# Gate and up products of the last half step in seven block products of halves

## The edit

In the last half step, hidden tiles 2 to 21 are taken in ten pairs. For the gate and for the up matrix of each pair, features are cut in two halves of 512, tokens in two halves of 256 and the pair in its two tiles, and the two by two blocks are multiplied by seven products instead of eight. A product has 4 blocks of features and so 12 matmuls of 256 columns. The first two hidden tiles are done as before, and the sums of token halves are made while they are. GpSimd makes the four sums of weight halves of each matrix; a weight quarter is rounded by ScalarE and subtracted by VectorE into one of six spots, four products ahead. Sums of products are built in three PSUM banks, by accumulation and by kept copies that VectorE adds. The gate uses ScalarE's Silu where it was a sigmoid and a product.

```diff
+QUARTERS, AHEAD = 6, 4
...
+        end, self.at = self.at, self.phase_base
+        self.lane(MAIN_LANE)
+        self.fast_x = [self.place(f"token_sums_{part}", [P, 4, KT // 2, SEQ // 2], F32R) for part in ("high", "low")]
+        self.at = end
+        self.lane(QUARTER_LANE)
+        self.quarters = [[self.place(f"quarter_{part}", [P, KT // 2, P], F32R) for part in ("high", "low")] for _ in range(QUARTERS)]
+        self.kept = [*(self.area("kept", SEQ // 2) for _ in range(2)), self.mean_ctx[:, :]]
+        self.raw = self.h_ctx[:, :, :].rearrange("p k t -> p (k t)").rearrange("p (s n) -> p s n", s=4)
+
...
+class FastTiles:
...
+    def token_sums(self, k):
+        walk, key = self.walk, (self.name, k)
+        walk.token_half_sums(key, k, self.part.hn, [self.part.hn_ready[k], self.part.hn_ready[k + 4]], self.sums_free)
+        walk.token_half_high(key, k, self.free)
+        walk.token_half_low(key, k)
+        self.sums_free = [("token_half", key)]
+    def quarter(self, q, matrices):
+        walk, (m, i) = self.walk, divmod(q, 7)
+        raw = walk.mem.raw
+        if i == 0:
+            at, c0 = matrices[m]
+            self.blocks[m] = [walk.weights(self.w, 0, KT, c0 + (at + x) * P, split=False) for x in range(2)]
+            (n1, _, v1), (n2, _, v2) = self.blocks[m]
+            walk.weight_sums((self.name, self.step, m), (n1, n2), v1, v2, self.sums_free)
+        (n1, s1, v1), (n2, s2, v2) = self.blocks[m]
+        spot, key, sums = walk.quarters.next(), (self.name, self.step, q), (self.name, self.step, m)
+        self.spots[q] = spot
+        source, ready = ((v1[:, 0:4], ("landed", n1)), (v1[:, 4:8], ("landed", n1)), (raw[:, 1], ("weight_sum", sums, 1)),
+                         (raw[:, 0], ("weight_sum", sums, 0)), (raw[:, 2], ("weight_sum", sums, 2)),
+                         (raw[:, 3], ("weight_sum", sums, 3)), (v2[:, 4:8], ("landed", n2)))[i]
+        walk.quarter_high(key, source, spot, ready, self.free)
+        walk.quarter_low(key, source, spot, ready)
+        if i == 5:
+            self.sums_free = [("quarter", key)]
+        if i == 6:
+            s1.free = s2.free = [("quarter", key), ("weight_sum", sums, 3)]
+    def run(self, ats, hidden, first, hidden_free):
+        walk, part, C = self.walk, self.part, SEQ // 2
+        ats = list(ats)
+        matrices = [(at, c0) for at in ats[::2] for c0 in (0, D_FF)]
+        self.step += 1
+        (hn_high, hn_low), (x_high, x_low) = part.hn, walk.mem.fast_x
+        tokens = [(x[:, 0:4, 0:C], x[:, 4:8, 0:C], t[:, 1, :, :], t[:, 0, :, :], t[:, 2, :, :], x[:, 4:8, C:SEQ],
+                   t[:, 3, :, :])
+                  for x, t in ((hn_high, x_high), (hn_low, x_low))]
+        count = 7 * len(matrices)
+        for q in range(min(AHEAD, count)):
+            self.quarter(q, matrices)
+        for q in range(count):
+            m, i = divmod(q, 7)
+            if q + AHEAD < count:
+                self.quarter(q + AHEAD, matrices)
+            key = self.name, self.step, q
+            self.product(key, i, (self.name, self.step, 7 * m), [x[i] for x in tokens], self.spots.pop(q))
+            late, self.late = self.late, []
+            for job in late:
+                job()
+            if q == count - 3:
+                walk.bring_next(1)
+            self.finish(key, i, (self.name, self.step, 7 * m), matrices[m][0], m % 2, hidden, first, hidden_free)
+        late, self.late = self.late, []
+        for job in late:
+            job()
+        return "product", key
+    def product(self, key, i, base, x, spot):
+        walk, at = self.walk, lambda n: (*base[:2], base[2] + n)
+        if i == 0:
+            self.held["a"] = walk.banks.next()
+        if i in (1, 3):
+            self.held["b" if i == 1 else "c"] = walk.mix.next()
+        bank = self.held["abacaca"[i]]
+        after = {2: [("kept", at(0))], 4: [("kept", at(2))], 5: [("kept", at(3))], 6: [("sum_out", at(4))]}.get(i, [])
+        if i in (2, 3, 4, 6):
+            after = [*after, *(("token_half", (self.name, k)) for k in range(KT // 2))]
+        if i in (0, 1, 3):
+            walk.open_sum(bank)
+        walk.quarter_products(key, bank.ap[:, 0:SEQ // 2], spot, x, i in (0, 1, 3), after)
+        spot.free = [("product", key)]
+    def finish(self, key, i, base, tile, up, hidden, first, hidden_free):
+        walk, C, kept = self.walk, SEQ // 2, self.walk.mem.kept
+        at = lambda n: (*base[:2], base[2] + n)
+        out = self.held["abacaca"[i]].ap[:, 0:C]
+        names = (self.name, tile, 0), (self.name, tile + 1, 0)
+        sides = ("left", "right")
+        if i in (0, 2, 3):
+            which = (0, None, 1, 2)[i]
+            walk.keep(key, kept[which], out, self.kept_free[which])
+        if i in (1, 4, 5):
+            which = {1: 0, 4: 2, 5: 1}[i]
+            if i in (1, 4):
+                self.temps[up, i // 4] = walk.temps.next()
+            spot = self.temps[up, 0 if i != 4 else 1]
+            half = slice(0, C) if i == 1 else slice(C, SEQ)
+            walk.sum_out(key, spot.ap[:, half], out, kept[which], at({1: 0, 4: 3, 5: 2}[i]), spot if i in (1, 4) else None)
+            self.kept_free[which] = [("sum_out", key)]
+            if i == 1:
+                self.held["b"].free = [("sum_out", key)]
+            if i == 5:
+                self.held["c"].free = [("sum_out", key)]
+        if not up:
+            if i == 5:
+                walk.gate_silu((names[1], "right"), self.temps[0, 1].ap[:, C:SEQ], self.temps[0, 1].ap[:, C:SEQ], ("sum_out", at(4)))
+            if i == 6:
+                walk.gate_silu((names[0], "both"), self.temps[0, 0].ap, self.temps[0, 0].ap, ("sum_out", at(5)))
+                walk.gate_silu((names[1], "left"), self.temps[0, 1].ap[:, 0:C], out, ("product", key))
+                self.held["a"].free = [("gate_silu", (names[1], "left"))]
+        elif i in (5, 6):
+            n = i - 5
+            gate, u, name = self.temps[0, n], self.temps[1, n], names[n]
+            high, low = hidden[0][:, tile + n - first, :], hidden[1][:, tile + n - first, :]
+            if n == 0:
+                walk.gated_both(name, u.ap, gate.ap, ("gate_silu", (name, "both")), at(5))
+            else:
+                walk.gated_left(name, u.ap[:, 0:C], out, gate.ap[:, 0:C], ("gate_silu", (name, "left")), key)
+                self.held["a"].free = [("gated_left", name)]
+                walk.gated_right(name, u.ap[:, C:SEQ], gate.ap[:, C:SEQ], ("gate_silu", (name, "right")), at(4))
+            gate.free = [("gated", name)]
+            walk.hidden_half(name, u.ap, high, hidden_free)
+            u.free = [("hidden", name)]
+            self.late.append(lambda: walk.lower(("hidden", name), ("hidden", name), u.ap, high, low))
...
-        self.swiglu(f"{names}{layer}", parts, w13, 0, w13, D_FF, w2, half_gate, main_norm=main_norm)
-
-    def swiglu(self, name, parts, w_a, a0, w_b, b0, w_down, gate, meanwhile=None, main_norm=None):
...
+            if fast and first:
+                last = fast.run(range(first, first + tiles), hidden[0], first, hidden_free)
+            for f in range(2 if fast and first == 0 else 0 if fast else tiles):
                 at = first + f
...
+                    if fast:
+                        fast.token_sums(2 * f)
+                        fast.token_sums(2 * f + 1)
...
+            if fast and first == 0:
+                last = fast.run(range(2, tiles), hidden[0], first, hidden_free)
...
@@ class Pool @@
+    def weight_sums(self, key, numbers, v1, v2, after):
+        raw = self.mem.raw.rearrange("p s (k n) -> p s k n", n=P)
+        self.wait_ge("landed", numbers[0])
+        self.wait_ge("landed", numbers[1])
+        self.wait_each(after)
+        self.e.tensor_tensor(raw[:, 0], v2[:, 0:4], v2[:, 4:8], ALU.add).then_inc(*self.mark("weight_sum", key, 0))
+        self.wait_ge("weight_sum", key, 0)
+        self.e.tensor_tensor(raw[:, 1], raw[:, 0], v1[:, 0:4], ALU.subtract).then_inc(*self.mark("weight_sum", key, 1))
+        self.e.tensor_tensor(raw[:, 2], v1[:, 0:4], v2[:, 0:4], ALU.subtract).then_inc(*self.mark("weight_sum", key, 2))
+        self.wait_ge("weight_sum", key, 1)
+        self.e.tensor_tensor(raw[:, 3], v1[:, 4:8], raw[:, 1], ALU.subtract).then_inc(*self.mark("weight_sum", key, 3))
...
@@ class Scalar @@
+    def token_half_high(self, key, k, free):
+        self.wait_ge("token_half_raw", key)
+        self.wait_each(free)
+        self.e.activation(self.mem.fast_x[0][:, :, k, :], self.mem.raw[:, 2:4].rearrange("p a (b n) -> p (a b) n", b=2), ACT.Copy) \
+            .then_inc(*self.mark("token_half_high", key))
+    def quarter_high(self, key, x, spot, ready, free):
+        self.wait_ge(*ready)
+        self.wait_each(free)
+        self.wait_free(spot)
+        self.e.activation(spot.ap[0][:, :, :], x, ACT.Copy).then_inc(*self.mark("quarter_high", key))
+    def keep(self, key, out, ps, free):
+        self.wait_ge("product", key)
+        self.wait_each(free)
```

(80 more changed lines are left out.)

## What the kernel has to compute

```python
def swiglu(x, w13, w2):
    a, b = jnp.split(x @ w13, 2, axis=-1)      # x: 512 x 1024, w13: 1024 x 5632
    return (jax.nn.silu(a) * b) @ w2           # w2: 2816 x 1024

def ffn_half_step(h, g, shift, scale, gate, w13, w2):
    return h + 0.5 * gate * swiglu(modulate(rms_norm(h, g), shift, scale), w13, w2)

# end of second_block, for the last layer
h = ffn_half_step(h, g_ffn2[i], m[6], m[7], m[8], w13_ffn2[i], w2_ffn2[i])
return rms_norm(h, g_final)
```

## Baseline

| | |
|---|---|
| time, median of 3 (lowest to highest) | 3630.06 us (3625.87 to 3632.63) |
| the profiled execution's own time | 3634.44 us |
| its span | 3632.5 us |
| mean granted clock of TensorE | 0.962 |
| PE busy | 3440.5 us, 95%, 19911 matmuls |
| PEld busy (weight loads) | 2834.4 us, 78% |
| DVE busy | 2148.4 us, 59% |
| ACT busy | 1031.5 us, 28% |
| POOL busy | 131.9 us, 4% |

### One profiled run, no edit

The page is one execution under the profiler, slowest core; times in us unless marked ns, Lnnn a source line. Parts: engine busy times, 40 slices in busy tenths (PEclk is TensorE's granted clock), DMA queues, the critical chain, the costliest instruction groups (busy, mean ns, idle before and its releaser), DMA issues. The chain is left out here.

```text
span 3632.5 us, 49233 instructions
## 1 busy us (share of the span) xinstructions
PE 3440.5 (95%) x19911; PEld 2834.4 (78%) x19911; DVE 2148.4 (59%) x4936; ACT 1031.5 (28%) x1604; POOL 131.9 (4%) x116
## 2 busy tenths in 40 slices
PE   5889889999999999899999999989999999999998
PEld 4655867887888888774688888878888886578887
DVE  6454656567667575764455767676766636544334
ACT  3354023222421212242432121222122125432222
POOL 0012010000000000100000000010000010000000
PEclk9998879999999999898999999989999999999999
DMA  8532024444234343330023434333333313023331
GB/s 176 146 95 67 3 58 131 121 132 112 86 99 116 99 114 95 99 87 17 24 64 99 111 93 115 97 107 87 106 105 103 106 53 110 13 73 95 94 104 64
DMA packets 646938, 333.94 MB, mean 92 GB/s; under 512 B 31659, under 2 KB 642935, under 8 KB 646456
## 3 DMA queue, kind: packets, MB, share of 16 engines
q1 hardware_dynamic: 645812, 330.63, 33.3%
q10 hardware_dynamic: 900, 0.18, 0.0%
HBM read 328.61 MB, written 2.77 MB: 91 GB/s over the span
## 5 line engine op out<-in xcount | busy, mean ns | idle before, releaser
L2105 PE MATMUL psum<-hn_high,high 128*128 128x512 f32 (+1 forms) x3136 | 1117.7, 356 | 9.4 <-DVE low L2550 9.3
L2107 PE MATMUL psum<-hn_high,low 128*128 128x512 f32 (+1 forms) x3136 | 1107.2, 353 | 0.0
L2106 PE MATMUL psum<-hn_low,high 128*128 128x512 f32 (+1 forms) x3136 | 1107.0, 353 | 0.0
L2635 DVE SCALAR_TENSOR_TENSOR partial<-stage,cond,partial 128x128 f32<-128x128 f32 x2592 | 701.8, 346 | 0.0
L2105 PEld LDWEIGHTS psum<-hn_high,high 128*128 128x128 f32 x3136 | 592.0, 189 | 116.1 <-issue 20.8
L2107 PEld LDWEIGHTS psum<-hn_high,low 128*128 128x128 f32 x3136 | 595.6, 190 | 82.0
L2106 PEld LDWEIGHTS psum<-hn_low,high 128*128 128x128 f32 x3136 | 591.7, 189 | 79.6 <-issue 0.5
L2550 DVE TENSOR_TENSOR low<-stage,high 128x1024 fp32r<-128x1024 f32 (+2 forms) x415 | 493.0, 1208 | 191.2 <-ACT high L1777 190.8
L1777 ACT ACTIVATE high<-stage 128x1024 fp32r<-128x1024 f32 (+2 forms) x415 | 415.3, 1025 | 500.5 <-DMA stage<-in_w_ffn 355.9
L2105 PE MATMUL psum<-hidden_high,high 128*128 128x512 f32 (+1 forms) x1408 | 496.4, 353 | 2.0 <-DVE hidden_low L2555 2.0
L2106 PE MATMUL psum<-hidden_low,high 128*128 128x512 f32 (+1 forms) x1408 | 494.6, 351 | 0.0
(11 more groups left out here) (316 smaller groups left out, 2962.6 us busy)
## 6 DMA issues: line engine op xcount, KB each, us to landing
stage<-in_w_ffn SPq DMA_DIRECT2D x240, 512.0 KB, 4.3
stage<-in_w_ada SPq DMA_DIRECT2D x768, 128.0 KB, 2.8
stage<-in_w_in SPq DMA_DIRECT2D x48, 512.0 KB, 4.6
stage<-in_w_out SPq DMA_DIRECT2D x24, 512.0 KB, 4.0
stage<-in_w_ffn SPq DMA_DIRECT2D x32, 384.0 KB, 3.8
stage<-in_w_gate SPq DMA_DIRECT2D x22, 512.0 KB, 4.0
stage<-in_w_up SPq DMA_DIRECT2D x22, 512.0 KB, 5.2
stage<-in_w_down SPq DMA_DIRECT2D x16, 512.0 KB, 3.9
```

The costliest lines, as they stand in the source:

```text
L2105: self.e.matmul(out, high[:, i], xh, start=first and n == 0, stop=False)
L2106: self.e.matmul(out, high[:, i], xl, start=False, stop=False)
L2107: done = self.e.matmul(out, low[:, i], xh, start=False, stop=last and n == nk - 1)
L2635: self.e.scalar_tensor_tensor(acc, view[:, k, :], by, acc, ALU.mult, ALU.add).then_inc(*inc)
```

## A guess before measuring

The prediction took TensorE to bound the stretch: -26 us (narrower products) + 15.5 (late start) + 3 (later groups) + 17 (chain after up matrices) + 4 (GpSimd) = +13.5 us, 3643 us, range 3622 to 3661 us.

## Measured

Run time went up by 1.2%.

The changed kernel takes 3673.20 us in the median (3669.87 to 3674.21, 4 runs) against 3629.24 us before (3625.87 to 3632.63, 4 runs). The ratio is 1.0122, with a 95% interval of 1.0109 to 1.0134: slower by 44 us. The profiled execution took 3669.87 us; its span is 3668.1 us.

What follows compares the result with a forecast made beforehand.

Steps and rivals of the forecast that it cites:

- the GpSimd term: In the gate and up matrices: GpSimd, busy over half of each matrix with weight sums, may slow VectorE further, 4 us more.
- The gain of TensorE: Gate and up products: 84 matmuls of 256 columns replace 48 of 512, 10.9 us becomes 9.6 us; twenty matrices give 26 us.
- The clock after a wait: At the late first product of the half step: the granted clock, lower after idle time, adds 2 us.
- The late start: Start of the half step: four token-sum blocks on VectorE, 22 us together, make the first product 13.5 us late; clock adds 2 us.
- The later groups' starts: The two later groups start with a residual and a quarter split unprepared: 1.6 us each, 3 us.
- The chain behind an up matrix: After an up matrix product 2 waits for a copy behind hidden roundings and VectorE's work: 2.5 us in seven matrices, 17 us.
- the sum of plain durations: Eleven operations after an up matrix, added in series: 6.4 us against about 3.9 us of matmuls.
- The strongest way to the other side: Engines overlap where the forecast put the chain after an up matrix in series, leaving only the start and the transitions: 3623 us.
- the transitions: Starts of the two later groups, with a residual and a quarter split unprepared: 1.6 us each, 3 us.

## Afterwards

### Why the forecast had the sign and missed the size

The forecast was 13.5 us slower, 3643 us, in a range that ended at 3661 us; it was 44 us slower. The main cause of the outcome is that the seven products save TensorE only 16 us and put new work on VectorE, ScalarE and GpSimd in places where TensorE then waits for it; the largest single part is GpSimd's weight sums, which hold up VectorE. With those sums left out the kernel took 3647.28 us instead of 3673.20 us.

Each matrix is done in seven products, numbered 0 to 6. Product 2 waits until ScalarE has copied the sum of product 0 (the kept copy), and product 6 waits until VectorE has added another sum out of the same bank.

**The step that failed is the size of the GpSimd term.** The forecast said that GpSimd "may slow VectorE further: 4 us more". It was 26 us. VectorE's subtraction of a weight quarter takes 0.69 us alone and about 1.7 us beside a sum on GpSimd, 159.3 us for 140 of them instead of 96 us. GpSimd's own sum grows from 1.29 us to 1.6 to 1.75 us. On TensorE, when the sums are left out, the gaps ahead of product 6 fall from 12.4 to 0.8 us over the half step, those for the kept copy from 18.6 to 12.7 us, the start is 1.7 us shorter, and about 5 us of slower matmuls go as well. The forecast had no wait ahead of product 6 at all.

The Trainium skill says in "SBUF — State Buffer", section "SBUF: two separate sides", that VectorE and GpSimd share a pair of SBUF ports which is locked and not divided: a VectorE operation with two SBUF inputs and a GpSimd operation that reads SBUF block each other, and whichever starts first keeps the pair for its whole instruction. The trace agrees that such a pair holds each other up, 1.72 us against 0.68 us, and that additions with an operand in PSUM keep 0.41 us beside GpSimd. It does not show that the wait is for the whole instruction: the two would take 0.69 + 1.29 = 1.98 us one after the other, and such a pair took 1.72 us.

The trace before already had a sign of it, in its timeline ahead of the half step; this subtraction usually takes 1.22 us:

```profile
3206.98 1.30 POOL L1737 TENSOR_TENSOR mean_main<-mean_main,tmp 128x512 f32<-128x512 f32 x1 [206.88 <-ACT tmp L1799]
3207.88 1.47 DVE L2550 TENSOR_TENSOR low<-stage,high 128x1024 fp32r<-128x1024 f32 x1 [1.65 <-ACT high L1777]
```

**The gain of TensorE was too large by 10 us.** The forecast took 0.114 us for a matmul of 256 columns and concluded that narrow tiles cost nothing extra, 26 us for twenty matrices. The pitch, the time from one matmul's start to the next, is 0.120 us: 1680 matmuls cost 10.1 us more, and 16 us are left. The row it rested on had moving tiles that start at byte 64 of a 512-byte row; here they start at byte 384. With the token sums moved to byte 64 two of their four products ran at 0.1136 us, so the place has a part in it; why the rest went to values between 0.1155 and 0.1255 us stays open. The total did not change (3671.91 us), since the waits for VectorE took the gain. So this error shows only once those waits are gone.

**The clock after a wait was foreseen at the start only, and the rest of it cost nothing net.** Behind some of the waits of 2.5 us the granted clock falls to 0.50, the 1.2 GHz level, while TensorE is working again. Here are the starts of products 2 and 6 and the window behind product 2, first for a matrix where the clock fell, then for one where it did not. A window's row has its length, the busy time of PE, PEld, DVE, ACT and POOL, the granted clock, the DMA share and GB/s:

```profile
3567.02 0.55 PE L2301 MATMUL psum<-token_sums_high,quarter_high 128*128 128x256 f32 x1 [2.50 <-ACT kept L2168]
...
3574.42 0.35 PE L2301 MATMUL psum<-token_sums_high,quarter_high 128*128 128x256 f32 x1
...
3567.00:3568.40 1.40, 1.38 (x6) 1.40 (x7) 1.40 (x3) 0.91 (x2) 0.00 (x0) 0.50 0.00 0
```

```profile
3425.25 0.36 PE L2301 MATMUL psum<-token_sums_high,quarter_high 128*128 128x256 f32 x1 [2.50 <-ACT kept L2168]
...
3432.65 0.35 PE L2301 MATMUL psum<-token_sums_high,quarter_high 128*128 128x256 f32 x1 [1.41 <-DVE tmp L3101]
...
3425.20:3426.60 1.40, 1.35 (x11) 1.38 (x12) 1.40 (x3) 0.95 (x2) 0.00 (x0) 1.00 0.00 0
```

Three of the seven waits were followed by the lower clock, which made the matmuls behind each 1.7 us longer. But from product 2 to product 6 it is 7.40 us in both cases shown, and 7.37 to 7.40 us in all seven: where the clock stays full, TensorE waits 1.4 us ahead of product 6 instead. VectorE sets the pace there. With the six half sums of each token block left out, five of the seven waits were followed by the lower clock, and the gate and up products still took 240.44 us, against 240.43 us. With the weight sums left out the waits are 1.6 us and the clock stays full behind them.

**The late start was right in total.** The forecast put four token blocks of 5.5 us on VectorE ahead of the splits, the first product at 3285 us in its count, 13.5 us late, and 2 us of clock: 15.5 us. Measured: blocks of 5.4 us, a start 15.0 us later, and 1.4 us more because the first product runs at a granted clock of 0.50. The parts differ a little: the two waits are 12.1 us, and the clock takes about 4 us, as it also falls behind the first of them. And 1.7 us of the late start are GpSimd's. With the six half sums of each block left out the start stretch fell from 39.2 to 27.2 us and the time by 13.3 us.

**The later groups' starts were right.** Forecast 1.6 us each, measured two waits of 1.44 us.

**The chain behind an up matrix was found in the right place, and its waits came as forecast, partly by luck.** Forecast were 2.5 us in seven matrices, 17 us; measured seven waits, 17.5 us. But the sum of plain durations was too high: without GpSimd's sums the same waits are 1.6 us, and the other 0.9 us comes with GpSimd's sums, most likely because VectorE arrives late. And the order is not the whole cost: with the hidden split moved later and GpSimd's sums kept, the time fell only from 3673.20 to 3669.10 us, as the wait came back ahead of product 6. With the sums left out it fell from 3647.28 to 3632.44 us.

The account in the trace, for the gate and up products of tiles 2 to 21, which went from 217.6 to 240.4 us: -16.0 us for fewer columns at the pitch measured, +18.6 us for the kept copy (seven gaps of 2.77 us where 0.12 us is usual), +17.3 us between the starts of products 2 and 6 (12.4 us of gaps ahead of product 6, the rest mostly the lower clock), +1.4 us for the clock at the first product, +1.2 us as product 6 runs at 0.126 us; together +22.5 of +22.9 us. The start adds 15.0 us and the down stretches 3.7 us.

The strongest way to the other side, only the start and the transitions remaining, 3623 us, did not come about even with GpSimd's sums and the order both out of the way: that kernel takes 3632.44 us, 9 us more. Its gate and up products take 204.9 us where the forecast's gain would leave 191.6 us, and 10.1 of these 13.3 us are the pitch.

### What to carry to other kernels

Before an operation is given to an idle engine, look whether it and the busy engine read the same memory: sums on GpSimd cost VectorE 63 us here, more than the 55 us that VectorE needed to make them. When fewer matmuls are paid for with vector work, count that work in the order of its engine between two products, not as a share: VectorE was busy for about 80% of these matrices and TensorE still waited for it in most of them. If a wait is to be removed by moving work, look at what stands where the work goes. And before a slower stretch of one engine is called a loss, look at when its next wait ends: here the lower clock only took the place of waiting.

### What the runs showed of the hardware

Two-input operations in SBUF of VectorE and GpSimd hold each other up: 0.69 us becomes 1.72 us and 1.29 us becomes 1.6 to 1.75 us, while VectorE's operations with a PSUM operand keep 0.41 us. The pitch of 256-column matmuls depends in part on the place of the moving tile in a 512-byte row (0.120 us at byte 384, 0.1136 us at byte 64 in two products of four). A wait of TensorE of 2.5 us was followed by 3 to 4 us at a granted clock of 0.50 in three of seven cases and by full clock in the others; in the kernel with the token sums at byte 64 and in the one without the half sums it was five of seven each. The seven waits of 1.6 us without GpSimd's sums were all followed by full clock, and so were seven such waits with the sums on VectorE.
